# Moving the read-out tables of a state-space scan from GpSimd to VectorE

## The diff under test

GpSimd's 48 operations go, with their buffer `ca_tmp` and their semaphore. VectorE builds the same tables in eight pieces (two directions, four sets of eight groups), each three operations of 1024 elements for all eight tokens, ahead of the powers and the first fold, and waits for the read-out matrices (`c_ready`) before the first piece. All who wait for the tables now wait for eight counts. Its scratch is `TP`, which the folds use later.

```diff
@@ -339,7 +338,7 @@
             load(n, RAW[n % 4][:].rearrange("p (k f) -> p k f", k=2), glu_v[:, 2 * i:2 * i + 2, :])
 
         sp.wait_ge(s.loc_in, 16 * L)
-        sp.wait_ge(s.ca_ready, 2 * L)
+        sp.wait_ge(s.ca_ready, 8)
         sp.wait_ge(s.gb_in, 16)
         sp.dma_start(ACC[:, 0:L, :], xs_v).then_inc(s.acc_in, 16)
 
@@ -417,25 +416,6 @@
         gp.wait_ge(s.pooled, 4)
         gp.dma_start(PWS[:], pool_w[0].rearrange("i c d -> c i d")).then_inc(s.pw_in, 16)
 
-        gp.wait_ge(s.mm_act, 56)
-        gp.wait_ge(s.c_ready, 16)
-        n = 0
-        for d in range(2):
-            for j in range(L):
-                e = j + 1 if d == 0 else L - j
-                q0 = d * G
-                out = CA[:, q0:q0 + G, j * SP:(j + 1) * SP]
-                pr = PR[:, e, q0:q0 + G].unsqueeze(2).to_broadcast([P, G, SP])
-                pi = PI[:, e, q0:q0 + G].unsqueeze(2).to_broadcast([P, G, SP])
-                if n:
-                    gp.wait_ge(s.ca_ready, n)
-                GP.tensor_tensor(out, C1[:, q0:q0 + G, :], pr, ALU.mult).then_inc(s.ca, 1)
-                gp.wait_ge(s.ca, 2 * n + 1)
-                GP.tensor_tensor(CT[:], C2[:, q0:q0 + G, :], pi, ALU.mult).then_inc(s.ca, 1)
-                n += 1
-                gp.wait_ge(s.ca, 2 * n)
-                GP.tensor_tensor(out, out, CT[:], ALU.add).then_inc(s.ca_ready, 1)
-        gp.wait_ge(s.ca_ready, 2 * L)
         gp.wait_ge(s.dd_in, 16)
         GP.tensor_tensor(DD[:], DD[:], ID[0:SP, 0:SP].unsqueeze(1).to_broadcast([SP, G, SP]), ALU.mult).then_inc(s.dd_ready, 1)
 
@@ -614,7 +594,7 @@
 
         def load_bias(k):
             if k == 7:
-                act.wait_ge(s.ca_ready, 2 * L)
+                act.wait_ge(s.ca_ready, 8)
             act.dma_start(bias_row(k)[:], b_ada[:, 2 * D + 512 * k:2 * D + 512 * (k + 1)])\
                .then_inc(s.bias_odd_in if k % 2 else s.bias_even_in, 16)
 
@@ -898,6 +878,26 @@
         h0 = BANK[6][:, 0:Q]
         for d in range(2):
             V.tensor_copy(H[:, d, :, 0], h0[:, d * G:(d + 1) * G]).then_inc(s.h_init, 1)
+
+        def from_state(d, h):
+            q0 = d * G + 8 * h
+            out = CA[:, q0:q0 + 8, :].rearrange("n g (j p) -> n g j p", p=SP)
+            ladder = [v[:, 1:L + 1, q0:q0 + 8] if d == 0 else v[:, L:0:-1, q0:q0 + 8] for v in (PR, PI)]
+            pr, pi = (v.rearrange("n e q -> n q e").unsqueeze(3).to_broadcast([P, 8, L, SP]) for v in ladder)
+            c1, c2 = (v[:, q0:q0 + 8, :].unsqueeze(2).to_broadcast([P, 8, L, SP]) for v in (C1, C2))
+            tmp = TP[:, 0:8 * P].rearrange("n (g j p) -> n g j p", g=8, p=SP)
+            tt(tmp, c2, pi, ALU.mult).then_inc(s.dve, 1)
+            tt(out, c1, pr, ALU.mult).then_inc(s.dve, 1)
+            count[0] += 2
+            dve.wait_ge(s.dve, count[0])
+            tt(out, out, tmp, ALU.add).then_inc(s.ca_ready, 1)
+            dve.wait_ge(s.ca_ready, 4 * d + h + 1)
+
+        dve.wait_ge(s.mm_act, 56)
+        dve.wait_ge(s.c_ready, 16)
+        for d in range(2):
+            for h in range(4):
+                from_state(d, h)
 
         powers = [(PR[:, L, :], AQ[:])]
         for i in range(4):
@@ -1240,7 +1240,7 @@
             channel_map(i, a)
             a += 1
 
-        pe.wait_ge(s.ca_ready, 16)
+        pe.wait_ge(s.ca_ready, 8)
         pe.wait_ge(s.dd_ready, 1)
         for b in range(16):
             if b >= 2:
```

More of the change, by code:

```diff
@@ L135, in build @@
     KK = at("kernels", [SP, G, 15, SP], R_A)
-    CT = at("ca_tmp", [P, G, SP], R_A + 30 * KBYTE)
     CS = at("c_rows", [P, 8, 3, N], R_X + 36 * KBYTE)
@@ L179, in build @@
              "cs_in", "inv_in", "dd_in", "dd_ready", "c_mm", "c_ready", "h0_mm", "h_init", "pad_zero", "pooled",
-             "ca", "ca_ready", "cx_h", "gates_w", "bias_even_in", "bias_odd_in", "pw_in",
+             "ca_ready", "cx_h", "gates_w", "bias_even_in", "bias_odd_in", "pw_in",
              "kk_mm", "kk_ready", "loc_in", "yd_w", "yr0", "yr1", "yr2",
```

## What the kernel has to compute

```python
for d in range(2):                       # forward, backward
    a_bar, b_bar = _discretize(a_re[d], a_im[d], log_dt[d], b_re[d], b_im[d])
    bu = einsum("gnp,blgp->blgn", b_bar, u)
    bu = bu.at[:, -1 if d else 0].add(a_bar * h0[d])      # latents only
    h = associative_scan(a1 * a2, a2 * b1 + b2, reverse=d == 1)
    y = y + real(einsum("gpn,blgn->blgp", c[d], h))
out = gelu(y) * sigmoid(gelu(y) @ w_glu)
x = x + g1 * (concat([pool_out, out]) @ w_out)
x = x + g2 * (square(relu(norm(x) @ w_mlp1)) @ w_mlp2)
```

## The kernel as it stood

| what | us |
|---|---|
| time, median of 3 runs (1408.01 to 1409.33) | 1408.06 |
| profiled execution: its time / its span | 1408.4 / 1406.6 |
| busy PE / DVE / ACT / POOL | 1265.9 / 909.6 / 306.4 / 625.9 |
| VectorE: last copy into the states ends, powers start | 209.8 |
| VectorE: level 0 up (4 folds) | 215.13 to 245.74 |
| VectorE: level 1 up, level 2 up, level 3 up | from 245.78, 274.72, 288.96 |
| VectorE: level 4, seven steps of 64 elements | 297.52 to 328.69 |
| VectorE: way down, level 0 from 369.97; last step ends | 330.21 to 399.12 |
| GpSimd: tables | 236.70 to 325.76 |
| TensorE: pooled maps / local kernels | 327.54 to 344.4 / 344.4 to 367.5 |
| wait for the last gate weights, then twelve matmuls in 7.95 us (eight before the wait in 3.45 us) | 371.03 to 392.08 |
| read-out, sixteen pairs of groups, 1.87 us each | 401.83 to 431.9 |
| ScalarE: evictions of the read-out, the first behind a table load of 1.28 us | 408.16 to 432.36 |

### Profiler output for the unedited kernel

How to read it: one execution, slowest core, us unless ns; L and a number is a source line. 1 busy time by engine, 2 the same in 40 slices (tenths; PEclk the granted TensorE clock), 3 DMA queues, 4 the chain that set the end, 5 groups by cost and what they waited for, 6 DMA issues and landing times.

```text
span 1406.6 us, 18516 instructions
## 1 busy us (share of the span) xinstructions
PE 1265.9 (90%) x6399; PEld 1062.3 (76%) x6399; DVE 909.6 (65%) x1238; ACT 306.4 (22%) x595; POOL 625.9 (44%) x458
## 2 busy tenths in 40 slices
PE   3869997847788898899999999999999999999995
PEld 0269894104467786799899889989988998998893
DVE  1778689999944765884664565466456545645648
ACT  2462324002122311641011001101101110110113
POOL 1100412992103378524733653573375356337436
PEclk9879998877989999999999999999999999999998
DMA  8711366530484511020110111011001001101003
GB/s 208 257 30 31 112 132 106 185 119 1 75 254 69 173 30 46 16 90 23 53 60 30 30 60 45 15 60 60 29 30 60 31 28 60 59 17 43 30 0 134
DMA packets 82834, 101.63 MB, mean 72 GB/s; under 512 B 31974, under 2 KB 66442, under 8 KB 82412
## 3 DMA queue, kind: packets, MB, share of 16 engines
q1 hardware_dynamic: 62360, 85.59, 20.8%
q0 software_dynamic: 3136, 12.06, 3.3%
q10 hardware_dynamic: 17300, 3.48, 1.3%
HBM read 89.53 MB, written 9.49 MB: 70 GB/s over the span
## 4 chain that ended last, share of the span: by engine, by line
PE 73%; POOL 12%; DVE 3%; DMA 3%; ACT 3%; SPq 2%; issue 2%; ACTq 1%; POOLq 0%; DVEq 0%
PE bank L1088 21%; PE bank L1090 21%; PE bank L1089 21%; POOL acc L459 4%; POOL from_state L437 2%; POOL acc L469 2%; DMA raw<-in_w_ada 2%; POOL ca_tmp L434 2%; POOL from_state L432 2%; SPq L350 1%; PE bank L1101 1%; ACT h_tile L506 1%; PE bank L1205 1%; PE bank L1231 1%; ACTq L483 1%
## 5 line engine op out<-in xcount | busy, mean ns | idle before, releaser
L469 POOL TENSOR_TENSOR acc<-acc,gated 128x512 f32<-128x512 f32 x288 | 401.8, 1395 | 391.7 <-DVE gated L1052 352.7
L1088 PE MATMUL bank<-x_hi,w_hi 128*128 128x384 f32 x992 | 332.8, 335 | 0.0
L1089 PE MATMUL bank<-x_lo,w_hi 128*128 128x384 f32 x992 | 332.2, 335 | 0.0
L1090 PE MATMUL bank<-x_hi,w_lo 128*128 128x384 f32 x992 | 332.1, 335 | 0.0
L1052 DVE TENSOR_TENSOR gated<-bank,gate_b 128x512 f32<-128x512 f32 x288 | 194.4, 688 | 117.8 <-PE bank L1090 96.3
L1088 PE MATMUL bank<-w_hi,f_hi 128*128 128x512 f32 x576 | 224.4, 390 | 1.4 <-DVE w_lo L1033 0.8
L1090 PE MATMUL bank<-w_hi,f_lo 128*128 128x512 f32 x576 | 224.4, 390 | 0.0
L1089 PE MATMUL bank<-w_lo,f_hi 128*128 128x512 f32 x576 | 224.4, 390 | 0.0
L1042 DVE TENSOR_TENSOR f_tmp<-relu 128x384 f32<-128x384 f32 x96 | 65.5, 682 | 210.9 <-ACT relu L716 210.5
L716 ACT ACTIVATE relu<-bank 128x384 f32<-128x384 f32 x96 | 47.2, 493 | 649.0 <-PE bank L1090 647.3
L1088 PEld LDWEIGHTS bank<-x_hi,w_hi 128*128 128x128 f32 x992 | 186.8, 188 | 0.7 <-issue 0.2
(11 more groups left out here) (237 smaller groups left out, 1500.6 us busy)
## 6 DMA issues: line engine op xcount, KB each, us to landing
raw<-in_w_mlp SPq DMA_DIRECT2D x64, 512.0 KB, 3.6
raw<-in_w_ada SPq DMA_DIRECT2D x48, 512.0 KB, 5.0
x_tile<-in_x_sample POOLq DMA_DIRECT2D x8, 512.0 KB, 8.4
raw<-in_w_in SPq DMA_DIRECT2D x8, 512.0 KB, 4.0
raw<-in_w_out SPq DMA_DIRECT2D x8, 512.0 KB, 7.0
acc<-in_x_sample SPq DMA_DIRECT2D x1, 4096.0 KB, 13.5
out<-acc SPq DMA_DIRECT2D x8, 512.0 KB, 2.6
inv_count_b<-in_inv_count POOLq DMA_DIRECT2D x4, 576.0 KB, 4.4
```

What stands on the lines that cost most here:

```text
L469: GP.tensor_tensor(a, a, BT[i % 4][:], ALU.add).then_inc(s.acc, 1)
L1088: mm(out, sh_, mh, start=first, stop=False)
L1089: mm(out, sh_, ml, start=False, stop=False)
L1090: return mm(out, sl, mh, start=False, stop=last)
```

## On the chip

Slower: a run takes 0.74% more time than it did.

The changed kernel takes 1418.98 us (median of 4 runs, 1417.7 to 1419.65) against 1408.2 us before: ratio 1.0074, 95% interval 1.0056 to 1.0091. It is slower by 10.8 us, the difference of the medians. The profiled execution took 1419.1 us, its span is 1417.3 us, 10.7 us longer than that of before.

What follows compares the result with a forecast made beforehand. The folds' end was taken to bound the read-out through the second weight copy: evictions ending 9.9 us later plus about 1.5 us for TensorE's slow restart, on 1408.2 us before, gave 1419.5 us, range 1414 to 1424.

Steps and rivals of the forecast that it cites:

- The path it named: In the scan, the folds' end holds the second weight copy on ScalarE and every read-out eviction behind it: +9.9 us.
- What the tables cost VectorE: On VectorE, 24 operations of 1024 elements take 30 us after a wait until 236.7 us; powers start 57 us later.
- What silence on GpSimd gives back: VectorE's folds shrink without GpSimd beside them, by about 3, 7, 4, 4 and 22 us by level: 40 us.
- The counter case: Far-stride folds on VectorE also fall to 1.36 us; folds end near 387 us, time about 1400 us; faster had 0.08.
- Where TensorE's gain went: TensorE's 30 us gain ends in some 17 us of idling after filling four banks; first eviction at 418.8 us.
- The clock: TensorE resumes slowly after idling in the read-out, as 12 matmuls took 0.66 us instead of 0.43: about 1.5 us.
- The folds' end: On VectorE, the last fold ends near 416.4 us, 17 us later than before.

## Review

### Why the prediction was right

The prediction was 1419.5 us (1414 to 1424), slower at 0.88; measured were 1418.98 us against 1408.2 us before. The path it named carried the loss; some of its sizes were off, and one was right in part by luck.

**Main cause.** The tables were put at the head of VectorE's queue, where they must wait for the read-out matrices. VectorE idled 25.45 us with the powers and the first folds behind that wait, most of which the kernel before did in that time, and then spent 29.2 us on the tables. The folds ended at 415.40 us in place of 399.12, 16.3 us later. A weight copy on ScalarE waits for that end and all read-out evictions stand behind it. Before, the copy had begun 6.7 us after the folds' end, behind other work, so 9.7 of the 16.3 us reached the first eviction. The last eviction came 10.7 us later (443.03 us against 432.36), about 1 us of it from the rest of the read-out, and the span grew by 10.7 us. With the tables moved behind the powers and first-level folds, and nothing else changed, the folds ended 26.8 us earlier and the kernel took 1390.78 us, 16 us less than the kernel before on the same chip (1406.8 us): the tables cost the same 29.2 us there, so it was the wait that turned a gain into a loss.

**What the tables cost VectorE.** Forecast: 30 us, and a start of the powers 57 us late. Measured: 29.2 us and 56.1 us. The price came from another operation of 1024 float32 elements (1.23 us) and held to the hundredth. With 16 of the 24 operations left out (the tables then lack their imaginary part) the kernel took 1398.7 us, and the first eviction came 21.6 us earlier: 19.2 us saved on the tables, and 2.4 us because the read-out matrices came earlier in that run.

**What silence on GpSimd gives back.** Forecast by level 3, 7, 4, 4 and 22 us, in all 40; measured 3.2, 6.8, 3.5, 3.5 and 22.4, with 0.5 on the way down 39.8. About 38 us of that are owed to the tables; 1.0 us came from another GpSimd operation that ran right after them. The steps of 64 elements, which made most of it, went from between 1.05 and 1.35 us to 0.27 us or less. The Trainium skill, SBUF — State Buffer, section "Who interferes with whom", states that a VectorE instruction with two SBUF inputs contends with a GpSimd instruction that reads SBUF, by an exclusive lock and not by a share of bandwidth. The traces agree with the contention: all the slowed folds are two-input operations, they were slowed from 237.09 to 327.20 us, while GpSimd built the tables and did its next operation (325.83 to 327.08 us), and in no fold after, and a 64-element operation lost three to four times its own length. That the lock holds through the whole of both operations is not shown: a fold operation of 1120 elements and a GpSimd operation beside it took 2.89 us a round, less than the sum of the 2.19 us and 1.07 us that they take with little or nothing beside them.

**The counter case.** The strongest case against a slower kernel was that folds over far strides might fall to the 1.36 us of near ones, once GpSimd was silent. It did not come true: 1120 elements took 2.16 us, near the 2.2 us that the operations of 1152 elements on the way down had taken all along.

**Where TensorE's gain went.** Forecast: the 30 us gained after the tables are lost again in a wait of some 17 us with four banks full, first eviction at 418.8 us. Measured: the gain was 27 to 28 us, ScalarE waited 36.79 us for the folds, the first eviction started at 417.87 us, and TensorE stood 15.37 us with four banks full. A longer stall, which the forecast did not name, came ahead of that: 18.55 us until the first quarter of the last fold level was done. With that weight copy put behind the twelfth eviction the kernel took 1401.92 us, 4.9 us less than the kernel before on the same chip, although the folds ended only 0.8 us earlier; so the wait of the copy carried the loss.

**The clock.** Forecast 1.5 us from a slow restart; the first two groups after the stall ran at a granted clock of 0.50 (1.2 GHz) almost throughout and lost 1.5 us. The size was partly luck. The forecast read it from twelve matmuls of the kernel before, at 0.66 us in place of 0.43, but those lost 12 times 0.23 us, 2.8 us, and they followed 11.36 us of idling, not some 17. In the experiments the restart cost 2.1 us after 12.54 us of idling and 1.8 us after 15.09 us.

**What was off.** The folds' end was put 1 us late (416.4 against 415.40). Most of it is the price of the tables, 30 us for the measured 29.2: the first two operations of a piece overlap a little (starts 1.14 us apart at 1.23 us each).

### What to carry to other kernels

Work moved to an in-order queue goes where its inputs are ready and nothing ready stands behind it: here the same 24 operations ahead of the powers and folds made the kernel 10.8 us slower, and behind the first-level folds 16 us faster. Before giving work to GpSimd beside VectorE, count what it takes from VectorE: GpSimd's tables took about 38 us from the folds, more than the 29.2 us that VectorE needs to build them. When a chain gets shorter, look for the next wait on the path to the end; here a weight copy that the evictions did not need, queued ahead of them, carried the delay over to TensorE.

### What the runs showed of the hardware

How closely the two engines were tied before had not been expected. Chain of waits (GpSimd) and timeline (VectorE) of the kernel before, in the 64-element steps:

```profile
301.74 1.07 POOL ca_tmp L434
302.88 1.26 POOL from_state L437
```

```profile
301.81 1.10 DVE L928 TENSOR_TENSOR states<-states,fold_q 128x64 f32<-128x64 f32 x1
302.95 1.26 DVE L920 TENSOR_TENSOR fold_p<-states,a_re 128x64 f32<-128x64 f32 x1
```

Each of these VectorE operations starts 0.02 to 0.08 us behind a GpSimd one and ends about 0.1 us behind it: 0.26 us of work became 1.05 to 1.35 us, while GpSimd's operations took 1.07 to 1.26 us. Long folds hold GpSimd up as well. Beside folds of 1120 elements its operations took 2.7 to 3.0 us, and the two engines take turns, each starting while the other runs and ending after it:

```profile
269.87 2.77 POOL ca_tmp L434
```

```profile
268.95 2.89 DVE L925 TENSOR_TENSOR states<-states,fold_p 128x1120 f32<-128x1120 f32 x1
271.87 2.81 DVE L928 TENSOR_TENSOR states<-states,fold_q 128x1120 f32<-128x1120 f32 x1
```

By the means of the traces before and after, one VectorE operation lost 0.8 us at 1136 elements, 0.7 us at 1120 and at 448, and 0.9 us at 64. So short operations suffer most for their length, and it is the number of VectorE operations beside GpSimd, more than their size, that sets the loss. A single encounter shows the same. With the tables behind the first-level folds, GpSimd has one operation left in the scan, which takes 1.26 us in the changed kernel, where VectorE idles. Here it fell beside a fold operation, which took 2.29 us in place of 1.34, and itself took 1.81 us (GpSimd, then VectorE):

```profile
223.19 1.81 POOL L420 TENSOR_TENSOR d_diag<-d_diag,identity 16x512 f32<-16x512 f32 x1 [14.17 <-DMA d_diag<-in_ssm_d]
```

```profile
223.90 2.29 DVE L916 TENSOR_TENSOR fold_q<-states,a_im_signed 64x1136 f32<-64x1136 f32 x1
```
